# Decoder layer on eight cores: the value product of an attention unit issued behind the score product of the unit two later

**Profile.** How to read it: one execution, slowest core, us unless ns; L and a number is a source line. 1 busy time by engine, 2 the same in 40 slices (tenths; PEclk the granted TensorE clock), 3 DMA queues, 4 the chain that set the end, 5 groups by cost and what they waited for, 6 DMA issues and landing times.

```text
span 2435.9 us, 40007 instructions; the slowest of 8 cores (2420.1 to 2435.9 us)
## 1 busy us (share of the span) xinstructions
PE 2324.1 (95%) x13382; PEld 1094.8 (45%) x13638; DVE 1240.5 (51%) x2483; ACT 1020.8 (42%) x2163; POOL 196.9 (8%) x475
## 2 busy tenths in 40 slices
PE   6999998999999999999999999999999999999998
PEld 3444443444444444444444444444444444444443
DVE  3443435554744675365443276546536743754343
ACT  4131235543652653365223275355535632743111
POOL 1011100010010001000101000100100010000000
PEclk9999999999999999999999999999999999999999
DMA  8989889785777667767997364853856556467542
GB/s 171 223 191 218 259 228 228 239 247 163 244 221 235 214 169 260 245 171 236 265 259 246 134 231 167 282 201 128 284 185 225 184 189 238 163 165 268 194 166 76
DMA packets 94744, 512.20 MB, mean 210 GB/s; under 512 B 14176, under 2 KB 14592, under 8 KB 53776
## 3 DMA queue, kind: packets, MB, share of 16 engines
q1 hardware_dynamic: 81584, 427.14, 51.8%
q0 software_dynamic: 7632, 47.32, 12.5%
q10 hardware_dynamic: 5328, 35.17, 4.3%
HBM read 483.61 MB, written 93.20 MB: 237 GB/s over the span
## 4 chain that ended last, share of the span: by engine, by line
PE 85%; DMA 5%; DVE 4%; issue 3%; ACT 2%; POOL 0%; DVEq 0%; SPq 0%; ACTq 0%; another core or an unknown queue 0%; POOLq 0%
PE ps L670 44%; PE ps L726 19%; PE ps L831 6%; PE ps L714 5%; PE ps L806 4%; PE psT L652 2%; PE psT L865 2%; DMA xsb<-x_prompt 1%; DMA ring<-scr_ff 1%; PE ps L880 1%; PE ps L848 1%; DVE xF L1355 1%; PE ps L827 1%; DMA xsb<-x_mid 1%; ACT arena L1193 1%
## 5 line engine op out<-in xcount | busy, mean ns | idle before, releaser
L670 PE MATMUL ps<-xF,ring 128*128 128x512 bf16 x5133 | 1191.0, 381 | 13.5 <-issue 2.5
L670 PEld LDWEIGHTS ps<-xF,ring 128*128 128x128 bf16 x5280 | 503.5, 98 | 600.4 <-issue 35.3
L726 PE MATMUL ps<-ring,gT 128*128 128x512 bf16 x2011 | 464.4, 381 | 13.8 <-DMA ring<-scr_ff 7.7
L1419 DVE SCALAR_TENSOR_TENSOR tb<-tb,ps 128x512 f32<-128x512 f32 x352 | 241.2, 685 | 406.8 <-ACT tb L1119 406.1
L1119 ACT ACTIVATE tb<-ps 128x512 f32<-128x512 f32 x352 | 210.2, 597 | 552.8 <-PE ps L670 538.6
L1424 DVE TENSOR_TENSOR gT<-tb,ps 128x512 bf16<-128x512 f32 x330 | 227.0, 688 | 181.2 <-PE ps L670 156.2
L726 PEld LDWEIGHTS ps<-ring,gT 128*128 128x128 bf16 x2068 | 197.2, 98 | 241.6 <-issue 22.0
L1099 ACT ACTIVATE junk<-ps 128x1024 bf16<-128x1024 f32 (+1 forms) x96 | 98.2, 1023 | 315.3 <-PE ps L726 198.4
L1193 ACT ACTIVATE arena<-ps,ust 128x256 bf16<-128x256 f32 (+1 forms) x384 | 177.1, 471 | 75.9 <-DVE ust L1493 47.3
L1732 POOL TENSOR_SCALAR stat<-stat 128x1 f32<-128x1 f32 (+1 forms) x199 | 46.8, 235 | 1756.8 <-ACT junk L1099 955.3
L831 PE MATMUL ps<-xM,wmix 128*128 128x512 bf16 x691 | 165.1, 379 | 0.9 <-DVE arena L1391 0.3
(11 more groups left out here) (209 smaller groups left out, 1691.6 us busy)
## 6 DMA issues: line engine op xcount, KB each, us to landing
ring<-scr_ff SPq DMA_DIRECT2D x238, 1024.0 KB, 7.7
xsb<-x_mid SPq DMA_DIRECT2D x96, 512.0 KB, 5.9
xsb<-x_prompt SPq DMA_DIRECT2D x64, 512.0 KB, 8.5
x_mid<-xsb SPq DMA_DIRECT2D x48, 512.0 KB, 8.0
ring<-w_ff POOLq DMA_DIRECT2D x17, 1024.0 KB, 14.0
scr_ff<-ring SPq DMA_DIRECT2D x17, 1024.0 KB, 15.5
scr_ff<-w_ff POOLq DMA_DIRECT2D x17, 1024.0 KB, 12.5
arena<-x_mid SPq DMA_DIRECT2D x32, 512.0 KB, 7.9
```

The costliest lines, as they stand in the source:

```text
L670: m = pe.matmul(ps[:, k, :], lhsT=w[:, kc, c0:c0 + 128], rhs=x[:, kc, :], start=kc == 0, stop=kc == 7)
L726: m = pe.matmul(ps[0:pn, pk + half, :], lhsT=lt, rhs=out_piece(n)[:, fc % 4, half * 512:(half + 1) * 512], start=fc == 0, stop=fc == NFC - 1)
L1419: i = dve.scalar_tensor_tensor(out=t, in0=t, scalar=1.0, in1=ps[:, banks_at.get(("g",) + key, 0), :], op0=ALU.add, op1=ALU.mult)
```

**Old kernel.**

- measured time, 2 runs: 2436.28 and 2436.54 us, median 2436.41 us
- the profiled execution: 2437.43 us, span of its slowest core 2435.9 us
- spans of the eight cores: 2420.1 to 2435.9 us, granted clock 0.993 to 0.997
- TensorE busy: 2324.1 us, 95%
- VectorE, ScalarE, GpSimd busy: 1240.5, 1020.8, 196.9 us
- chain that ended last: TensorE 85%, DMA 5%, VectorE 4%, issue 3%, ScalarE 2%
- one product of 128x512 (L670, L726): 381 ns from its start to its end
- score, value products, transpositions: 384 (274 and 222 ns), 508 (286 and 225 ns), 760 (219 ns)

**Reference program.**

```python
x = x + 0.5 * rms_norm(swiglu(rms_norm(x, g), w_ffn1_in, w_ffn1_out), g2)      # D=1024, D_FF=2816
q_swa, k_swa, v_swa, q_mem, x_rnn, g_rnn = split(rms_norm(x, g3) @ w_in)
# window attention: 8 heads over 2 key heads, head_dim 64, blocks of 128 rows, keys of 2 blocks, with sinks
s = einsum('bnqkgd,bnskd->bnkgqs', qb, kk) * 64**-0.5
p = sink_softmax(s, sinks, mask)
o_swa = einsum('bnkgqs,bnskd->bnqkgd', p, vv)
# memory attention: 4 heads over 256 memory rows
p = softmax(einsum('bthd,bmhd->bhtm', q, mk) * 64**-0.5)
o_mem = einsum('bhtm,bmhd->bthd', p, mv)
# recurrence: causal conv, gates r and i, linear scan
r = sigmoid(u @ wa + ba);  i = sigmoid(u @ wx + bx)
log_a = -8 * r * softplus(-lam);  a = exp(log_a)
h = scan(a, sqrt(-expm1(2 * log_a)) * (i * u));  o_rnn = h * gelu(g_rnn)
x = x + rms_norm(concat[o_swa, o_mem, o_rnn] @ w_out, g4)
x = x + 0.5 * rms_norm(swiglu(rms_norm(x, g5), w_ffn2_in, w_ffn2_out), g6)
```

**Patch.** The value product of unit u-2 moves from step 4u+1 to step 4u, directly behind the score product of unit u. The transposition of unit u-1 moves from step 4u+3 to 4u+1, and the copies on ScalarE move with both: the copy of the value product's result now stands ahead of the first half of the exponentials at 4u+1 and the copy of the transposed probabilities behind it. The gate products r and i of the recurrence move from steps 8 and 12 to 10 and 14 (of 28 for each half of the channels), and the exponential "a" from 15 to 16.

```diff
--- before.py
+++ after.py
@@ -128,7 +128,7 @@
 NOP = 9
 NS = 24
 
-RG_AT = [("conv", 1), ("conv2", 3), ("ub", 5), ("r", 8), ("i", 12), ("a", 15), ("a2", 18), ("b", 20), ("iu", 22), ("ab", 23), ("scan", 24), ("o", 25)]
+RG_AT = [("conv", 1), ("conv2", 3), ("ub", 5), ("r", 10), ("i", 14), ("a", 16), ("a2", 18), ("b", 20), ("iu", 22), ("ab", 23), ("scan", 24), ("o", 25)]
 RG_STEP = {28 * c + n: (st, c) for c in range(2) for st, n in RG_AT}
 RG_LAST = 28 + 25
 
@@ -892,9 +892,9 @@
             u, ph = n // 4, n % 4
             if ph == 0 and u < 12:
                 qk(t, u)
-            if ph == 1 and 0 <= u - 2 < 12:
+            if ph == 0 and 0 <= u - 2 < 12:
                 pv(t, u - 2)
-            if ph == 3 and 0 <= u - 1 < 12:
+            if ph == 1 and 0 <= u - 1 < 12:
                 ptr(t, u - 1)
             st, c = RG_STEP.get(n, ("", 0))
             if st in ("r", "i"):
@@ -1198,15 +1198,15 @@
             u, ph = n // 4, n % 4
             if n == 1 and t != MIX_ORDER[0]:
                 load_wo(t, proj_mm, (("g", 1), t))
-            if ph in (1, 2) and u < 12:
-                exps(t, u, ph - 1)
-            if ph == 2 and 0 <= u - 2 < 12:
+            if ph == 1 and 0 <= u - 2 < 12:
                 kind, a, jp = UN[u - 2]
                 pv_mm.wait_ge(act, (t, u - 2))
                 c0 = 2 * jp if kind == "swa" else 4
                 i = act.activation(out=omixT[:, c0:c0 + 2, a * 128:(a + 1) * 128], in_=halves(ps[:, OB, 0:256]), func=AF.Copy)
                 o_done.then_inc(i, (t, u - 2))
-            if ph == 3 and 0 <= u - 1 < 12:
+            if ph in (1, 2) and u < 12:
+                exps(t, u, ph - 1)
+            if ph == 1 and 0 <= u - 1 < 12:
                 kind, a, jp = UN[u - 1]
                 pt_mm.wait_ge(act, (t, u - 1))
                 if u - 1 > 0:
```

**Estimate beforehand.** TensorE was taken to bound the kernel. From 2436.4 us, 10.5 for joined products and 5.8 for the gate's wait came off and 5 for new waits was added: 2425, taken as 2427 for shifting bank waits, range 2412 to 2442.

**After the run.** The kernel needs nearly the same time, 0.38% more.

The changed kernel is slower: 2448.32 us against 2438.58 us for the kernel before, medians of the runs of both. The ratio is 1.0038 with a 95% interval from 1.0023 to 1.0052, 9 us. In some executions of most kernels the cores of one die, or of both, ran at a lower granted clock and took up to 2870 us; a median is over all executions unless said otherwise, and the ratios and intervals leave those executions out. The forecast was 2427 us, 9 us less than before.

What follows compares the result with a forecast made beforehand.

Steps and rivals of the forecast that it cites:

- What bounds the kernel: TensorE, busy 95% of the span with 85% of the last-ending chain; only shortening its queue or a wait in it counts.
- The saving of joined products: Score and value product back to back in TensorE's queue: 0.09 to 0.13 us saved per unit, 9 to 12 us over 96.
- The wait of value products on a gate's tanh: The gate product no longer takes the bank ahead of a value product, so this 5.8 us wait should go.
- The waits on the transposition bank: TensorE's waits for that bank, 15.8 us in 10 cases, fall on other steps and should stay about as large.
- 5 us allowed for new waits of late normalisations: Allowance for new waits where feed-forward row work on VectorE or ScalarE uses up the transposition's shorter slack: 5 us.
- the slack of the transposition: From normalisation to transposition: two steps instead of four, 3.7 us instead of 7.5, about 2.3 us left after ScalarE's copies.
- The strongest way to the other side: Late normalisations make one unit in three wait 1 us at the transposition: 32 us, ending near 2452 us with the savings.

**Why the prediction was wrong.**

The main cause of the slowdown is that the transposition of the probabilities was moved two steps ahead. Moved alone, with the value product left where it was, it made the kernel slower by 0.46% (2447.6 against 2434.8 us), about as much as the whole change did (0.38%). Moved one step ahead instead of two, with everything else of the change kept, the time was level with before (ratio 0.9996, interval 0.9984 to 1.0008). Moved one step ahead in only two of the eight tiles, where its longest waits lay, and two steps in the other six, the ratio fell from 1.0032 to 1.0006 in the same series. Leaving it at its old step was no way out: with the value product and the gates moved and the transposition left, one value product in three waited for the copy of the transposed probabilities, 26.4 us on the slowest core, and the kernel was slower by 0.67% (2452.2 against 2434.8 us).

"On the mean core" below is a mean over the eight cores of one profiled execution. Point by point:

- **What bounds the kernel, said to be TensorE's queue with each attention piece in it.** Right. Everything that moved the time was either a gap in that queue, a wait in it, or its clock.
- **The saving of joined products, forecast as 9 to 12 us.** The mechanism was right and the size a little high. The gap ahead of a value product is 0.095 us, near the forecast's lower bound of 0.09, but it was counted for all 96 units. Only 80 value products have a score product to stand behind, and 5 of them already did. 75 x 0.095 = 7.1 us. No run measured this saving by itself.
- **The wait of value products on a gate's tanh, 5.8 us, should go.** Right: 0.2 us is left on the slowest core. Whether the earlier value product or the later gate steps did this is not shown, as no run parts the two; with the transposition moved alone 4.7 us of it stayed on the mean core.
- **"The waits on the transposition bank ... should stay about as large".** This step failed. They grew from 15.8 to 19.6 us on the slowest core and from 15.5 to 20.3 us on the mean core, again in ten places, because the place within VectorE's queue counts and not only the number of meetings. Where the earlier step puts the transposition directly behind the row transposition of the feed-forward part while VectorE still has maxima, scan and a row addition ahead of the eviction, the one wait lasts 4.40 us; where VectorE is free it lasts 1.48 us. Two row transpositions also began to wait for the copy, 2.4 us.
- **5 us allowed for new waits of late normalisations.** This term failed: it was too small and named the wrong wait. The transposition hardly ever waited for the normalisation, 0.4 us. What waited were the score products, 10.2 us instead of 1.8 on the mean core. The copy of the transposed probabilities takes 1.0 us of ScalarE ahead of the second half of the exponentials, and the next score product needs the banks that this half reads. The forecast put that copy into the slack of the transposition and did not follow it to the score product. With both halves ahead of the copy those waits fell to 0.5 us; the row transpositions then waited 8.3 us for the copy and the transposition 4.5 us for the normalisation, and the time was still 0.23% above before.
- **The clock was left out of the sum.** The time short of the full clock, which is (1 - granted clock) x span, rose from 12.1 to 19.2 us on the mean core. Of these 7.1 us, 4.1 lie at two new falls behind new waits: near 1687 us behind 4.40 us of idle TensorE, on all eight cores, and near 2143 us behind 2.40 us, on seven. With the transposition one step later in those two tiles, both falls vanished and 5.2 us of clock time came back. So the two places cost nearly twice their waits. Another 3.0 us lie between 380 and 450 us.

Together on the mean core: waits +11.8 us (the gate's wait already taken off), clock +7.1, joined products -7.1, which makes 11.8 us against a measured 9.5 us of span. The sum of the forecast had the joined products (10.5 us against 7.1) and the gate's wait (5.8 us against 5.1 on the mean core) roughly right. Against them it allowed 5 us, where all other waits grew by 16.9 us and the clock took 7.1 us. These 19 us that it did not allow for are why its range, up to 2442 us, did not hold 2448.3 us.

The strongest way to the other side was named as late normalisations, 32 us, ending near 2452 us. The direction of the danger was seen, its place was not: the transposition waited 0.4 us for normalisations, so it is chance that the measured 2448.3 us lies near that figure.

The page "TensorE: Matmul & The Clock Gate" of the Trainium skill, in its section on why this matters, warns that idle gaps of TensorE between bursts of products bring it back to the lower of its two levels, 1.2 GHz. The trace agrees: 22 full products took 6.93 us behind the wait of 4.40 us and 4.92 us where no wait stood ahead of them.

One part stays open: the wait for one weight piece near 400 us. It was 4.0 us on the mean core of the changed kernel, with 6.0 to 12.5 us on four cores, and 1.1 us in the kernel before, with 7.7 us on one core. Together with the waits and the clock around it, the stretch from 380 to 450 us holds 8.3 of the 18.9 us by which waits and clock time grew. It does not explain the slowdown: the wait is longer still (5.1 us) with the transposition one step later, which is level with before, and 0.6 us with the transposition moved alone, which is slow. And in the series with tiles 5 and 7 altered, the fastest core of an execution took 2418.1 us before, 2426.1 us changed and 2416.4 us with the two tiles altered (means over the executions that the ratios count); in the profiles the fastest core has no such wait. Why the wait came on more cores in some kernels than in others is not shown. The waits of the score products by themselves did not make a kernel slow either: with the two tiles altered they were still 8.7 us, and the time was level with before.

**What to carry to other kernels.**

When a piece moves within a fixed order on several engines, check each buffer that it takes and each engine that serves it, not only its own slack: who wants the same bank next, and what stands in the queue of the engine that must empty it. Two users of one bank need work between them that is longer than that queue; here eleven products in between turned a wait of 4.40 us into 0.93 us. A gap saved 75 times at 0.095 us is lost again in two bad meetings, as each also brings the clock down.

**What the runs showed of the hardware.**

- A product on half the rows or columns, entered behind full products, starts 0.095 us late. Four score products take 0.32 us to the next start whether a full product or a value product follows, and four value products 0.34 us to a full product.
- The granted clock fell on seven of eight cores behind a wait of 2.40 us that followed eight row transpositions, and on none behind a wait of 1.48 us that followed eight row transpositions at about the same place of the kernel before. With the transposition put back at its old step it fell near 1680 us on seven of eight cores, where a wait of 1.48 us and one of 1.05 us end 2 us apart; so a single longer wait is not needed. On the slowest core of the changed kernel, behind the fall at 2143 us the clock was 0.82 and 0.76 of full in two stretches of 4 us, and 1.00 in the next.
- Cores of one run differ by 27 us (2424.5 to 2451.9 us) though all do the same work; their order follows their granted clock, from 0.995 to 0.988. The four slowest are the four with a long wait near 400 us.
